# Bf16 products on constants in three waits of TensorE in each mixer, and two modulation chunks behind the rank products

## The diff under test

Three new names in the plan of each layer, each with a call of `keep_busy` on TensorE: `busy_small` (10 products, bank 4) ahead of the wait for `qv_act` and `qk_dve`, `busy_ac` (6, an `odd` name) between `acT` and the first `cb`, `busy_merged` (6, bank 4) ahead of the first turned merged rows. In layer 1 `busy5` (5, bank 4) follows the rank products. In layer 0 the last two modulation chunks, `next_ada(6, 8)`, move from behind the turned rows of stream 1 to behind the rank products, and ScalarE's `take_row` from behind the modulated rows to behind its copy of the second gathered half. In both layers the selection's gathering of the first group moves from behind the first expert's `up` into it, ahead of its last two products.

```diff
     gates(0)
+    plan.append(("busy_small", ADA_BANK))
     accumulate("ada1")
...
     odd("ac"), odd("acT")
+    odd("busy_ac")
...
+                keep_busy(l, "busy_small", 10)
                 pe.wait_ge(qv_act, 3 * l + 3)
                 pe.wait_ge(qk_dve, 3 * l + 3)
...
                 fills(ins, "acT")
+                keep_busy(l, "busy_ac", 6)
                 pe.wait_ge(xbc_ready, 3 * l + 3)
...
+                keep_busy(l, "busy_merged", 6)
                 for s in range(2):
                     pe.wait_ge(row_merged, 2 * l + s + 1)
...
                 turn_x(l, "x2T", (1,))
-                next_ada(6, 8)
                 pe.wait_ge(s0_act, 3 * l + 3)
...
                 fills(ins, "rank")
+                next_ada(6, 8)
+                if l == L - 1:
+                    keep_busy(l, "busy5", 5)
...
                             for c in range(4):
+                                if i == 0 and h == 1 and c == 2:
+                                    gather(tally, rnd, 0, SELECTED)
                                 ins = mm(o, xgh[g % 2][:, 4 * h + c, :], w[:, c], start=False, stop=h == 1 and c == 3, skip_group_check=True)
...
                             if rnd == 0 and l < L - 1:
                                 turn_mod(l, 0, "adaT_next")
-                            gather(tally, rnd, 0, SELECTED)
...
                 modulate("x2T", 1, lambda: root_of(0, 1))
-                if l < L - 1:
-                    take_row(l, 0, "ada_next")
...
                     gathered(0, 1)
+                    if rnd == 0 and l < L - 1:
+                        take_row(l, 0, "ada_next")
                     piece(2)
```

More of the change, by code:

```diff
@@ L229, in make_plan @@
     sides(5, 6, 7)
+    plan.append(("busy_merged", ADA_BANK))
     for s in range(2):
@@ L240, in make_plan @@
         plan.append(("busy4", 4))
+        plan.append(("busy5", 4))
     plan.append(("rt", 5))
```

## The program it belongs to

```python
mod = silu(c) @ w_ada[l] + b_ada[l]                    # sh1, sc1, g1, sh2, sc2, g2
out, k, v, h_fin = token_mixer(x * (1 + sc1) + sh1, ...)
x = layer_norm(ALPHA * x + g1 * out, ln_g[l, 0], ln_b[l, 0])
ff = hier_moe(x * (1 + sc2) + sh2, ...)
x = layer_norm(ALPHA * x + g2 * ff, ln_g[l, 1], ln_b[l, 1])

# token_mixer
proj = h @ w_in                                        # q, k, v, z, xbc, dt, u, gv, three gates
merged = g0 * (y_att @ w_branch[0]) + g1 * (y_ssm @ w_branch[1]) + g2 * (y_gm @ w_branch[2])
return merged @ w_o

# hier_moe: one group of four by w_coarse, two experts of its eight by w_fine
y = sum over the two of gate * (silu(x @ w1[e]) * (x @ w3[e])) @ w2[e]
```

## The kernel as it stood

| | |
|---|---|
| median of 3 runs | 1266.91 us (1265.58 to 1268.49) |
| profiled execution | 1266.91 us |
| its span, first to last instruction | 1265.1 us |
| TensorE busy | 1200.8 us, 95% |
| VectorE busy | 963.9 us, 76% |
| ScalarE busy | 720.1 us, 57% |
| mean granted TensorE clock | 0.976 |

### Its profile

How to read it: one execution, slowest core, us unless ns; L and a number is a source line. 1 busy time by engine, 2 the same in 40 slices (tenths; PEclk the granted TensorE clock), 3 DMA queues, 4 the chain that set the end, 5 groups by cost and what they waited for, 6 DMA issues and landing times.

```text
span 1265.1 us, 15747 instructions
## 1 busy us (share of the span) xinstructions
PE 1200.8 (95%) x5950; PEld 940.7 (74%) x5953; DVE 963.9 (76%) x1151; ACT 720.1 (57%) x692; POOL 74.6 (6%) x121
## 2 busy tenths in 40 slices
PE   4989999999999999999989999999998999999994
PEld 0767777877677888888857777777777888888883
DVE  0745657787689889888877475758858998888887
ACT  1543544553567777677754355445436776777773
POOL 0401000101000000000020010010000000000000
PEclk8999998999999999999999999989999999999997
DMA  9988863637899999999957877444449999999980
GB/s 356 301 288 304 304 225 118 199 134 295 320 356 357 389 366 355 354 361 342 362 137 251 316 254 278 167 141 168 165 157 336 382 384 360 356 345 363 347 317 34
DMA packets 99490, 358.83 MB, mean 284 GB/s; under 512 B 9188, under 2 KB 12736, under 8 KB 83024
## 3 DMA queue, kind: packets, MB, share of 16 engines
q1 hardware_dynamic: 87504, 295.12, 63.8%
q0 software_dynamic: 11904, 62.63, 14.1%
HBM read 352.92 MB, written 5.83 MB: 284 GB/s over the span
## 4 chain that ended last, share of the span: by engine, by line
PE 70%; DVE 13%; ACT 5%; DMA 5%; issue 3%; DVEq 3%; ACTq 1%; SPq 0%; POOL 0%; POOLq 0%
PE bank L955 66%; DVE wl L1874 4%; PE bank L958 4%; ACT wh L1561 2%; DMA first<-in_w_ada 2%; DMA raw<-in_w_in 1%; DMA adaw<-in_w_ada 1%; DVE merged L1874 1%; DVEq L2227 1%; DVE seg L2351 1%; DVE tmp L2211 1%; DVE tmp L1874 1%; DMA decay<-decay_rows 1%; DVE xbc L2146 0%; DVE xbc L2143 0%
## 5 line engine op out<-in xcount | busy, mean ns | idle before, releaser
L1874 DVE TENSOR_TENSOR wl<-raw,wh 128x2048 fp32r<-128x2048 f32 (+1 forms) x268 | 607.2, 2275 | 114.3 <-ACT wh L1561 60.7
L1779 ACT ACTIVATE wh<-raw 128x2048 fp32r<-128x2048 f32 x192 | 367.4, 1915 | 51.1 <-PE bank L955 36.0
L955 PE MATMUL bank<-wh,xgh 128*128 128x512 f32 x512 | 209.9, 410 | 0.0
L955 PE MATMUL bank<-wh,xgl 128*128 128x512 f32 x512 | 203.6, 398 | 0.0
L1561 ACT ACTIVATE wh<-raw 128x2048 fp32r<-128x2048 f32 (+1 forms) x76 | 142.3, 1873 | 69.9 <-PE bank L955 49.7
L955 PE MATMUL bank<-wl,xgh 128*128 128x512 f32 x512 | 140.4, 395 | 0.0
L955 PE MATMUL bank<-wh,hTh 128*128 128x512 f32 x448 | 129.8, 412 | 0.9 <-ACT hTh L1590 0.5
L955 PE MATMUL bank<-wh,hTl 128*128 128x512 f32 x448 | 123.2, 396 | 0.5 <-DVE hTl L1874 0.5
L955 PE MATMUL bank<-wl,hTh 128*128 128x512 f32 x448 | 122.8, 395 | 0.2 <-DVE wl L1874 0.2
L955 PEld LDWEIGHTS bank<-wl,xgh 128*128 128x128 f32 x512 | 96.1, 188 | 23.5 <-DVE wl L1874 0.2
L955 PEld LDWEIGHTS bank<-wh,xgl 128*128 128x128 f32 x512 | 97.0, 190 | 20.3
(11 more groups left out here) (301 smaller groups left out, 1391.0 us busy)
## 6 DMA issues: line engine op xcount, KB each, us to landing
raw<-in_moe_w SPq DMA_DIRECT2D x256, 512.0 KB, 5.2
raw<-in_moe_w SPq DMA_DIRECT2D x64, 1024.0 KB, 6.4
raw<-in_w_in SPq DMA_DIRECT2D x52, 1024.0 KB, 6.0
adaw<-in_w_ada POOLq DMA_DIRECT2D x32, 1024.0 KB, 6.6
raw<-in_w_branch SPq DMA_DIRECT2D x12, 1024.0 KB, 5.3
raw<-in_w_ada SPq DMA_DIRECT2D x8, 1024.0 KB, 9.8
raw<-in_w_o SPq DMA_DIRECT2D x8, 1024.0 KB, 4.9
first<-in_w_ada SPq DMA_DIRECT2D x4, 1024.0 KB, 17.5
```

The lines of the kernel that those rows point to most:

```text
L955: return behind(nc.tensor.matmul(*args, **kw))
L1779: tally(A_(wh[c][:, :], slot[r], ACT.Copy), part_high[c])
L1874: return V.tensor_tensor(o, a, b, op)
```

## On the chip

Change in run time: -0.55%.

The changed kernel takes 1259.97 us, the median of eight runs (1256.94 to 1263.27), against 1266.9 us for eight runs of the kernel before (1262.0 to 1271.57). The ratio is 0.9945, 95% interval 0.9927 to 0.9963: 7.0 us less, between 4.7 and 9.3. The forecast was 8.4 less, 1258.5 us. The direction, the range and the size hold. Three costs of some 1 us each were missing from the sum, and the gains were together some 2 us larger than forecast, so that the forecast is as near as it is partly by luck. Several terms turned out to be means over executions that differ, which one trace can't show.

A forecast was written before the change was run, and what follows sets the result against it. TensorE, busy 95% of the span, bounds the kernel, through waits and half-clock stretches. Terms 1.5 - 0.65 + 3.0 + 1.05 + 1.7 + 1.3 + 0.5 = 8.4 us take 1266.9 to 1258.5 us; range 1254.5 to 1263.8.

The forecast's parts named there:

- busy_small, layer 0 (+1.5): Value rows: the 3.35 us wait covers ten products and the low-clock stretch behind it goes; 1.5 us won, bounds 0.8 to 1.7.
- busy_small, layer 1 (-0.65): Ahead of the score products, without cover: products cost 1.9 us, waits give part back; 0.65 us lost, bounds 0 to -1.9.
- busy_ac (+1.5 each, 3.0): Six uncovered products behind the sums `ac` lift the clock; 1.5 us won per layer, bounds -1.4 to 2.2.
- The first case taken: Behind `ac` the clock stays up through the six products: a gain of 2.2 us per layer.
- The clock rival with the transposes: Clock falls behind `ac` all the same, only short transposes following: pair worth -1.5, not 3.0; 1263.0 us; chance 0.18.
- busy_merged (0 and +1.05): Merged rows: six products fit the 1.83 us wait; layer 0 keeps its clock already, 0; layer 1 wins 1.05 us.
- The chunks (+1.7): Layer 0: two modulation chunks move into the 2.12 us wait behind the rank products; 1.7 us won, bounds 0 to 1.8.
- the read of `need`: Rival: TensorE's register load and branch behind chunks and busy5 take the wait's place; 1261.3 us; chance 0.1.
- The gathering (+1.3, +0.5): Selection's gathering inside the first expert brings the first hidden row earlier: 1.3 us won in layer 0, 0.5 in layer 1.
- busy5 (0): Behind layer 1's rank products: 1.07 us of products in a 1.9 us wait, worth 0 in itself.
- The claim behind the sum: All 8.4 us are won ahead of the expert loops, which are products without a gap; memory follows.
- the clock falls in places that are busy now: Sign that the forecast is wrong: low-clock stretches appear where TensorE is busy now; no size given.

The follow-up runs named there:

- e7: Kernel before plus busy_ac alone, in both layers: 1264.74 us, 3.3 less than before (0.8 to 6.0).
- e4: Changed kernel without busy_ac in both layers: 1266.33 us, 0.5 less than the kernel before (-2.3 to 3.3).
- e2: Kernel before with the reordering alone (chunks and gathering moved), no added products: 1269.18 us, -0.1 less than before (-3.2 to 3.0).
- e11: Kernel before with the reordering (chunks and gathering moved) and busy5: 1264.99 us, 4.7 less than before (1.6 to 7.6).
- e1: Changed kernel with the reordering taken back, so the added products alone: 1264.72 us, 3.4 less than the kernel before (0.4 to 6.3).
- e9: e3 with 40 more TensorE instructions (waits that hold already) at the start: 1260.22 us, 9.5 less than the kernel before (6.8 to 12.2).
- e12: e3 with 14 products on constants in the start's waits and 12 padding instructions: 1259.29 us, 8.1 less than the kernel before (5.6 to 10.7).
- e3: Changed kernel with busy_small in layer 0 alone: 1258.86 us, 7.6 less than the kernel before (4.7 to 10.4).
- e5: Kernel before with 47 never-executed TensorE instructions in layer 0's untaken expert branch, moving layer 1's code: 1268.43 us, 0.1 less (-3.0 to 3.4).
- e10: Kernel before with 34 more TensorE instructions (waits) at the start: 1270.45 us, -1.9 less than before (-4.3 to 0.5).
- e6: e3 with 209 instructions in layer 0's untaken expert branch, moving layer 1's code: 1259.77 us, 8.6 less than the kernel before (5.8 to 11.5).

## Afterwards

### Why the prediction was right, point by point

*busy_small, layer 0 (+1.5).* Right in its own trace, 1.53. On average over traces 2.1, because the trace of before was one of the milder ones (9.13; others up to 10.32). The cover was judged rightly: the start of the queries didn't move (77.50, 77.53).

*busy_small, layer 1 (-0.65).* Measured -0.5. The step held: the products take the place of the wait for `qT` and `kT` and cost the rest. By the stages it is the part that should be left out.

*busy_ac (+1.5 each, 3.0).* The first case taken was the right one, and the mean is 1.2 and 3.1, together 4.3; by times 3.3 alone (e7) and some 6 in the whole kernel (e4). The term was too low by 1.3. What was wrong is the shape of the term: it isn't a fraction of a gain but, in layer 0, a gain of 1.3 to 2.6 us in the executions in which the clock would fall (88.39 to 89.73 us against 87.1), and a cost of some 0.8 in those in which it wouldn't (86.41 in e2 and 86.22 in e11, whose traces have neither products nor a low stretch there).

*The clock rival with the transposes.* It did not come true: behind `ac` the clock stayed at 1.00 in both layers of all eight traces with `busy_ac` (211.00:217.50 and 822.00:828.50 above are the first). That short products and transposes alone let the clock fall there these eight traces can't test, since six products stand ahead of them. Of the twelve places without `busy_ac` ten fit it, with 3.4 or 6.8 us at 0.50; layer 0 of e2 and of e11 doesn't, with the clock at 1.00 behind nothing but short products and transposes (210.00:216.50 above). It stays open.

*busy_merged (0 and +1.05).* 0.9 in layer 1. Layer 0 was put at 0 since its clock was 1.00 in the one trace; with the chunks moved and no `busy_merged` it falls in three traces of three and costs 1.0. In the four traces with neither it stays up.

*The chunks (+1.7).* 1.67 us, in every trace in which the clock stays up at the merged rows. Of the 5.0 us to the gathering 5.22 were measured: 0.23 of "issue" stands behind the chunks. So the chunks and the read of `need` together fill the wait, and TensorE starts 0.2 us later than forecast, not by a gain's worth; that rival was wrong.

*The gathering (+1.3, +0.5).* In layer 0 1.3 in the pair of traces, 12.36 us against a forecast of 12.3. In layer 1 0.4 in that pair and 0.2 on average, since low stretches stand there in traces of both kinds. It passed through the experts unchanged, as claimed: from the first hidden row to the last scatter it is 285.7 us in all fourteen traces.

*busy5 (0).* In itself nothing. Between the rank products and the first hidden row of layer 1 the clock was low for 3.4 us or more in all six traces without it, and in four of the eight with it (e1, e4, e9, e12). That it helps to keep the clock is likely and not shown.

*What was missing.* The claim behind the sum was that what is won ahead of the experts comes out at the end. Three things take from it. The jump: 1.1 us, from adding code, whatever it does. The stretch at 135 to 142 us: 1.2 on average. And layer 1's modulation weights: in the changed kernel, e1, e3, e9 and e12 TensorE waits 1.5 to 1.9 us for them where it waited 0.26 before, 1.0 on average over the seven traces.

```profile
713.11 1.06 PE L959 MATMUL bank<-adaw,cT 128*32 128x512 f32 x8 [1.71 <-DMA adaw<-in_w_ada]
```

The load isn't issued later (8.3 us behind the first score product of the layer in all fourteen) but takes longer: in these five traces it lands 8.2 to 8.6 us after its issue, in the other nine 6.9 to 7.1. What it shares the DMA engines with there is not shown.

The table's 10.3 less 1.1, 1.2 and 1.0 is 7.0, which is also what the times give; that close is chance, since they are good to 2.3 us. The forecast of 8.4 had no term for the three costs, 3.3 us, and its gains were too low by 1.9, most of it in `busy_ac` (1.3) and `busy_small` (0.7). The two errors offset each other: that the forecast is within 1.4 us of the median is partly luck, while the sign and the order of size of each part were right. Of its signs for being wrong one was seen, "the clock falls in places that are busy now" (135 to 142 us), and it cost about what a part brings.

### What to carry to other kernels

Where the clock falls differs from execution to execution (34 and 44 us at 0.50 between 60 and 1240 us in the traces of before and e5, which execute the same instructions), so one trace with a low stretch is a sample: price a keep-busy product as its cost in every run against a chance of the loss, and read the same stage in many traces before you add one. Add such products where a wait covers them (layer 0 here, 2.1 us won) and not where they replace a wait that something else ends anyway (layer 1, 0.5 us lost), and leave alone a low clock whose end is set by loads (the start: 31 to 40 us at 1.00 in e12, and the first turned query at 77.53 us, as in the changed kernel). After any edit that adds or moves instructions look at the jumps, in the sequencer's own records: code that does nothing brought a wait of 3.53 us there in e10, and such a wait cost 1.1 us here.

The best versions run are e3, e6, e9 and e12, all with `busy_small` in layer 0 alone: 7.6 to 9.5 us less than before, with intervals that overlap each other and the changed kernel's 7.0. That one of them beats the changed kernel is argued from the 0.5 us of the table, not shown by a time.

### What was not expected of the hardware

TensorE stood for 3.0 to 3.6 us at a taken jump for which the kernel gives a hint (BRANCH_PREFETCH_HINT) in seven of fourteen traces, depending on where the code stands (34 instructions made the difference in e10, and 47 that are never executed did at the second jump of e5).

The clock can fall in the middle of a row of products: at 135 us the only waits in the 3 us ahead are of 0.17 us, and the rows there are small (`dtrow` 0.29 us for two, `ada_row` 1.06 us for eight). It did so in five of the seven traces with `busy_small` in layer 0 and in e7, which is without it.

```profile
132.59 0.29 PE L962 MATMUL bank<-cst,dtrow 16*128 16x16 f32 x2
132.81 1.06 PE L959 MATMUL bank<-cst,ada_row 128*128 128x8 f32 x8
133.80 1.16 PE L959 MATMUL bank<-kT,qT 64*128 64x128 f32 x8
135.13 2.00 PE L959 MATMUL bank<-cTk,qT 64*128 64x128 f32 x8 [0.17 <-DVE dtx L1884]
137.06 2.07 PE L959 MATMUL bank<-wh,hTh 128*128 128x512 f32 x4
```

The kernel before varies by 16 us, 1260.81 to 1277.23 over the 94 runs, and most of it goes with the mean granted clock: 1272.7 us on average at 0.971 or less, 1263.7 at 0.978 or more.
